# Projection tiles: two products of the high weights in one 512-column matmul

## The chip, the cores and the metric

The kernel runs on one core of a Trainium2 chip. A core has TensorE (PE, matrix products into the accumulation buffer PSUM), VectorE (DVE), ScalarE (ACT) and GpSimd (POOL), which run beside each other and wait on semaphores, and DMA queues that move data (here issued by SyncE, SP). The metric is the device time of one launch in microseconds.

## The reference

One inference step of a two-layer trunk for a prompt of 512 tokens and a sample group of 8 tokens, all in fp32. Width is 2048.

```
layer 0:  h = rmsnorm(x); u, z_p, q, k, v, o, z_m, gates = split(h @ w_in0)      # w_in0: 2048 x 7176
          pooling mixer on u, times silu(z_p); mLSTM (4 heads of 256) on q, k, v, times sigmoid(o), silu(z_m)
          x = x + concat(y_pool, y_m) @ w_out0                                   # 2048 x 2048
layer 1:  h = rmsnorm(x); q, kv_c, kv_s, kv_w, gates, z = split(h @ w_in1)       # 16 heads of 128, 4 kv groups
          three attention branches (compressed blocks, selected blocks, window), gated sum, times silu(z)
          x = x + o @ w_out1
out:      rmsnorm(x), states and new cache rows
```

Most of the arithmetic is in the four products of the 520 tokens with w_in0, w_out0, w_in1 and w_out1.

## The kernel before

**Data.** Activations lie transposed: 128 channels on the partitions, the 520 tokens (512 of the prompt and 8 of the sample) along the free axis, 16 blocks of channels (k). A product in fp32 precision is made from single-pass matmuls (type fp32r) of numbers split in two: x = hi + lo. `HH` and `HL` hold the high and low part of the input, [128, 16, 520] each; `WH` and `WL` those of two tiles of 128 weight columns, [128, 2, 16, 128].

**A projection tile** is 128 output channels by 520 tokens, summed over 16 blocks k. `project` (matmul at L442) issues for each k the three products WH x HH, WH x HL and WL x HH; the low-by-low one is left out. Each product is two matmuls of 260 tokens, one per PSUM bank, so a k-step has six matmuls, and each loads its 128x128 weights anew. All three products of a bank add up in the same 260 columns. Two tiles alternate over two pairs of banks; `project` waits for `proj_read` of the tile that used its banks before, and tells `proj_done`.

**The tiles in order.** One small gate tile (L1223), 16 tiles of the pooling mixer (P), 40 of the mLSTM heads (M, ten per head), the output projection of layer 0 (four tiles by `project`, the first `LEAD` = 2 pairs, and the other twelve by `quick_product`, L670, a scheme with fewer products), the gate tile of layer 1 (`gate_tile`, L459, 48 columns of weights), 56 tiles of layer 1 (A, fourteen per group of heads) and its output projection in the same way. Between the parts of a tile PE does the other work of the layer, in an order written out by hand: transposes, scores, products of the attention.

**Around a tile.** SP loads the weights (L373); ScalarE makes the high half (`split_hi`, L398) once the tile that used the place is done; GpSimd the low half (`split_lo`, L414). VectorE empties the banks with one operation over 520 columns: `empty0` (L520, L522) in layer 0; L715 in the output projections, which adds the residual; L2291 and L2435 in layer 1. In layer 1 the tiles j = 0, 1, 2, 3, 6, 8 of a group are rotated: ScalarE first copies the two halves of the partitions swapped into `RS` (L1850, L1851), and VectorE reads the banks in L2310 and L2311. Gate tiles j = 10 to 13 all use banks 2 and 3 and are emptied inside the attention loop at every fourth of its 16 turns (L2435). The loop's softmax exponentials are L1863 on ScalarE, the turn of their results on PE is L1586. `y_lo` (L552) makes the low part of the input of an output projection on VectorE, block by block, and PE waits for it with `h_ready`. Plain f32 matmuls (transposes and attention products) stand in L1282, L1293, L1315, L1611 and L1615.

Of the kernel before, what the change touches and what calls it, by code (L numbers as in the profile page):

```python
# [18 lines left out]
ALU = mybir.AluOpType  # L19
# [7 lines left out]
HALF = TA // 2  # L27
NT = TP // P
# [170 lines left out]
def trunk(nc, I, O):  # L199
    ctx = ExitStack()  # L200
    with ctx:
# [22 lines left out]
        with nc.sbuf_tensor("h_hi", [P, KT, TA], F32R) as HH, nc.sbuf_tensor("h_lo", [P, KT, TA], F32R) as HL:  # L224
            pass
        FINAL = sb("final_rows", [P, 2 * KT * TA])
# [191 lines left out]
        def project(pe, t, h_need=None, part=(0, KT), bank=None, between=None, tell=False, order=range(KT), far=False):  # L418
# [14 lines left out]
            m = 48 if isinstance(t.n, int) and t.n == G1_BASE else P  # L433
            for at in range(*part):
                k = order[at]
                if at == KT // 2 and between is not None:
                    between()
                if h_need is not None and at % 2 == 0:
                    pe.wait_ge(S["h_ready"], h_need + at + 2)
                for x, (w, h) in enumerate(((WH, HH), (WH, HL), (WL, HH))):  # L440
                    for c in range(2):
                        mm = nc.tensor.matmul(PS[0:m, bank + c, 0:HALF], lhsT=w[:, t.w, k, 0:m],  # L442
                                              rhs=h[:, k, c * HALF:(c + 1) * HALF],
                                              start=(at == 0 and x == 0), stop=(at == KT - 1 and x == 2))
                if tell and at < KT - 1:
                    mm.then_inc(S["k_read"], 1)
            if part[1] == KT:
                mm.then_inc(S["proj_done"], 1)

# [18 lines left out]
        def ps2(t, q=slice(0, P)):  # L468
            return PS[q, 2 * t.p:2 * t.p + 2, 0:HALF]
# [46 lines left out]
        def empty0(dve, t, out, scale=None):  # L516

            dve.wait_ge(S["proj_done"], t.n + 1)
# [188 lines left out]
        def out_dve(dve, own, r, base, late=None):  # L707

            def empty(i, j):
                t = Tile(base, 2 * i + j)  # L710
                dve.wait_ge(S["proj_done"], t.n + 1)
                dve.wait_ge(S[f"x_res{j}"], (i + 8 * r + 1) * 16)
                of = ps2(t) if i == 0 else ps_pair(4 + 2 * t.p) if i < LEAD else ps_pair(
# [966 lines left out]
        def _(act):  # L1680
# [127 lines left out]
            for g in range(4):  # L1808
# [14 lines left out]
                for j in range(10):  # L1823
# [20 lines left out]
                    act.wait_ge(S["proj_done"], t.n + 1)  # L1844
                    if j not in (4, 5, 7, 9):

# [96 lines left out]
        def _(dve):  # L1943
# [54 lines left out]
            empty0(dve, Tile(P_BASE, 0), S0b["ub"][:, 0, 16:536])  # L1998
# [29 lines left out]
            for g in range(4):  # L2028
# [3 lines left out]
                if g:  # L2032
                    empty0(dve, t0, ub[:, 0, 16:536])
                empty0(dve, t1, ub[:, 1, 16:536])
# [23 lines left out]
                empty0(dve, t2, zt[:, 0])  # L2058
                empty0(dve, t3, zt[:, 1])
# [12 lines left out]
            for h in range(4):  # L2072
# [9 lines left out]
                for j in range(4):  # L2082
                    empty0(dve, Tile(M_BASE, j, h, 10), S0["kT" if j >= 2 else "qT"][:, j % 2],
# [6 lines left out]
                empty0(dve, Tile(M_BASE, 4, h, 10), vT[:, 0])  # L2090
# [6 lines left out]
                for i in range(NT):  # L2097
# [10 lines left out]
                    if i == 0:  # L2108
                        empty0(dve, Tile(M_BASE, 5, h, 10), vT[:, 1])
# [46 lines left out]
                for j in range(2):  # L2156
                    empty0(dve, Tile(M_BASE, 6 + j, h, 10), vT[:, j])
# [17 lines left out]
                empty0(dve, Tile(M_BASE, 8, h, 10), kT[:, 0])  # L2175
# [11 lines left out]
                empty0(dve, Tile(M_BASE, 9, h, 10), kT[:, 1])  # L2187
# [18 lines left out]
            TT(halves(XR[0:48, 0]), ps2(t, slice(0, 48)), halves(r1[0:48]), ALU.mult).then_inc(proj_read[t.p], 1)  # L2206
# [18 lines left out]
            for g in range(4):  # L2225
# [23 lines left out]
                for j in range(10):  # L2249
# [170 lines left out]
                for n in range(16):  # L2420
# [100 lines left out]
```

## Time and profile before

| | |
|---|---|
| median of the timed runs | 2135.51 us (2134.84 to 2136.41) |
| span of the profiled execution | 2133.5 us |
| mean granted clock of PE | 0.997 of 2.4 GHz |
| busy: PE, DVE, ACT, POOL | 99%, 52%, 36%, 29% |
| chain that ended last, by engine | PE 92%, DVE 5%, ACT 1%, issue 1% |

Lines of a timeline give the start in us, the time until the group's last end in us, engine, line, operation, what it writes and reads, and the number of instructions merged (x2); idle time of the engine before it and what ended it stand in brackets. PEld is TensorE's loading of weights, which overlaps its matmuls. Matmuls are pipelined: one lasts longer in the profile than the distance to the next.

### The profile page before, as it was taken

What the parts mean: (1) busy time and instruction counts of PE and PEld (TensorE: products, weight loads), DVE (VectorE), ACT (ScalarE), POOL (GpSimd) and SP (SyncE); (2) the same over time, 40 slices, a digit from 0 to 9 for tenths busy, and PEclk for the clock granted to TensorE, in tenths of its full rate; (3) what the DMA queues carried; (4) which work ended last, traced back from release to release, by engine and by line L of the source; (5) the groups of instructions that cost most, each with busy time, mean ns of one, the idle gap of its engine ahead of it and who ended that gap; (6) DMA issues with size and microseconds to landing.
All of it is one profiled execution on the core that took longest, in us unless ns stands there. A gap on an engine that the chain in (4) does not pass through costs nothing.

```text
span 2133.5 us, 43258 instructions
## 1 busy us (share of the span) xinstructions
PE 2103.8 (99%) x17683; PEld 1999.6 (94%) x17683; DVE 1107.6 (52%) x2036; ACT 771.5 (36%) x1091; POOL 618.7 (29%) x472
## 2 busy tenths in 40 slices
PE   7999999999999999999999999999999999999998
PEld 7999999989999899998998998999999998999998
DVE  6422325235152369885246532664337642568886
ACT  5311123233232353463234322442234422346554
POOL 2444443424434240004330243214331242212000
PEclk9999999999999999999999999999999999999999
DMA  7333555637447334556554345353545246342344
GB/s 257 97 86 103 157 154 119 201 109 188 144 107 215 109 95 140 145 139 199 147 134 113 98 109 150 99 144 81 153 115 138 81 116 167 90 135 71 108 126 135
DMA packets 455914, 281.43 MB, mean 132 GB/s; under 512 B 19640, under 2 KB 446200, under 8 KB 454419
## 3 DMA queue, kind: packets, MB, share of 16 engines
q1 hardware_dynamic: 455723, 278.73, 47.2%
q8 instruction: 139, 2.28, 0.5%
q14 instruction: 52, 0.43, 0.1%
HBM read 249.87 MB, written 45.99 MB: 139 GB/s over the span
## 4 chain that ended last, share of the span: by engine, by line
PE 92%; DVE 5%; ACT 1%; issue 1%; DMA 0%; SPq 0%; DVEq 0%; ACTq 0%
PE ps L442 61%; PE ps L670 11%; PE ps L1513 3%; PE ps L1611 2%; PE ps L1586 2%; PE ps L1615 2%; PE ps L1412 1%; PE ps L1547 1%; PE ps L1338 1%; PE ps L1437 1%; PE ps L1282 1%; DVE h_lo L536 1%; DVE h_lo L552 1%; PE ps L1265 1%; PE ps L1347 1%
## 5 line engine op out<-in xcount | busy, mean ns | idle before, releaser
L414 POOL TENSOR_TENSOR w_lo<-w_raw,w_hi 128x512 fp32r<-128x512 f32 (+1 forms) x468 | 618.5, 1354 | 1333.5 <-ACT w_hi L398 995.6
L442 PE MATMUL ps<-h_hi,w_hi 128*128 128x260 f32 x3840 | 802.4, 290 | 5.5 <-DVE h_lo L552 5.4
L442 PE MATMUL ps<-h_hi,w_lo 128*128 128x260 f32 x3840 | 774.1, 283 | 0.0
L442 PE MATMUL ps<-h_lo,w_hi 128*128 128x260 f32 x3840 | 772.4, 283 | 0.0
L442 PEld LDWEIGHTS ps<-h_hi,w_hi 128*128 128x128 f32 x3840 | 596.4, 189 | 29.3 <-issue 17.0
L442 PEld LDWEIGHTS ps<-h_hi,w_lo 128*128 128x128 f32 x3840 | 592.2, 189 | 0.0
L442 PEld LDWEIGHTS ps<-h_lo,w_hi 128*128 128x128 f32 x3840 | 591.2, 188 | 0.0
L398 ACT ACTIVATE w_hi<-w_raw 128x2048 fp32r<-128x2048 f32 x108 | 205.9, 1907 | 534.4 <-PE ps L442 515.4
L520 DVE TENSOR_TENSOR scratch<-ps,rstd 128x520 f32<-128x520 f32 x48 | 33.6, 700 | 266.1 <-PE ps L442 265.5
L1863 ACT ACTIVATE scratch<-ps,scratch 128x128 f32<-128x128 f32 (+3 forms) x128 | 66.4, 524 | 126.2 <-DVE scratch L2343 125.8
L670 PE MATMUL ps<-h_hi,w_hi 128*128 128x260 f32 x384 | 108.5, 282 | 0.2 <-issue 0.2
L670 PE MATMUL ps<-h_lo,w_hi 128*128 128x260 f32 x384 | 108.4, 282 | 0.0
L670 PE MATMUL ps<-h_hi,w_lo 128*128 128x260 f32 x384 | 108.3, 282 | 0.0
L1850 ACT ACTIVATE rstd<-ps 64x520 f32<-64x520 f32 x24 | 14.5, 603 | 207.2 <-PE ps L442 207.2
L1513 PE MATMUL ps<-scratch 128*128 128x128 f32 (+3 forms) x256 | 80.0, 435 | 0.0
L670 PEld LDWEIGHTS ps<-h_hi,w_hi 128*128 128x128 f32 x384 | 72.3, 188 | 0.5 <-issue 0.3
L670 PEld LDWEIGHTS ps<-h_lo,w_hi 128*128 128x128 f32 x384 | 72.3, 188 | 0.0
L670 PEld LDWEIGHTS ps<-h_hi,w_lo 128*128 128x128 f32 x384 | 72.2, 188 | 0.0
L670 PE MATMUL ps<-quick_ab,w_hi 128*128 128x260 f32 x384 | 70.2, 284 | 0.6 <-DVE w_lo L624 0.6
L2310 DVE TENSOR_TENSOR scratch<-ps,scratch 128x520 f32<-128x520 f32 x16 | 11.2, 700 | 113.8 <-ACT rstd L1851 113.8
L2228 DVE COPY scratch<-ps 128x512 f32<-128x512 f32 x32 | 22.1, 691 | 80.8 <-PE ps L1412 75.4
L597 ACT ACTIVATE w_hi<-w_unsplit 128x1024 fp32r<-128x1024 f32 x36 | 38.0, 1061 | 66.2 <-DVE w_unsplit L606 59.2
(412 smaller groups left out, 2685.0 us busy)
## 6 DMA issues: line engine op xcount, KB each, us to landing
w_raw<-in_w_in SPq DMA_DIRECT2D x113, 1024.0 KB, 5.8
w_raw<-in_w_out SPq DMA_DIRECT2D x48, 512.0 KB, 5.4
scratch<-in_cache_kv_sel SPq DMA_DIRECT2D x256, 64.0 KB, 1.9
scratch<-in_cache_kv_win SPq DMA_DIRECT2D x128, 128.0 KB, 2.5
scratch<-in_cache_kv_cmp SPq DMA_DIRECT2D x256, 64.0 KB, 2.0
out_kvw_s<-in_cache_kv_win SPq DMA_DIRECT2D x24, 512.0 KB
x_scratch<-xy SPq DMA_DIRECT2D x2, 4160.0 KB, 14.4
x_res<-x_scratch SPq DMA_DIRECT2D x32, 260.0 KB, 2.8
```

The lines of the kernel that those rows point to most:

```text
L398: nc.scalar.activation(WH[:, t.w, :, n], WR[:, t.p, :, n], ACT.Copy).then_inc(S["w_hi"], 1); own.done("w_hi")
L414: ins = nc.gpsimd.tensor_tensor(WL[:, t.w, k:k + 4, 0:n], WR[:, t.p, k:k + 4, 0:n], WH[:, t.w, k:k + 4, 0:n].bitcast(F32), ALU.subtract)
L442: mm = nc.tensor.matmul(PS[0:m, bank + c, 0:HALF], lhsT=w[:, t.w, k, 0:m], rhs=h[:, k, c * HALF:(c + 1) * HALF], start=(at == 0 and x == 0 ...
L520: ins = nc.vector.tensor_tensor(halves(out), ps2(t), halves(RS[:]), ALU.mult)
L597: nc.scalar.activation(WH[:, a, k], of, ACT.Copy).then_inc(S["q_hi"], 1)
L670: mm = nc.tensor.matmul(PS[:, bank, 0:HALF], lhsT=w[:, a, kk], rhs=h[:, y], start=(x in (0, 1, 3) and y == 0 and z == 0), stop=(y == 7 and ...
L1513: mm = M(PS[:, r, 0:(i + 1) * P], lhsT=qt[:, jj, i * P:(i + 1) * P], rhs=kT[:, r, 0:(i + 1) * P], start=True, stop=True)
L1586: mm = T(PS[:, 4 + r, s * P:(s + 1) * P], pr[:, 2 * (n % 2) + r, s * P:(s + 1) * P], ident)
L1611: M(PS[:, to, 0:P], lhsT=pt[:, 0, s * P:(s + 1) * P], rhs=vr[:, 0, s * P:(s + 1) * P], start=(s == 0), stop=(s == i))
L1615: M(PS[:, to, P:2 * P], lhsT=pt[:, 1, s * P:(s + 1) * P], rhs=vr[:, 1, s * P:(s + 1) * P], start=False, stop=(s == i), skip_group_check=True)
L1863: ins = A(pr[:, 2 * (n % 2) + r, 0:L], PS[:, r, 0:L], ACT.Exp, bias=S1["st"][:, 4 + n % 2, r:r + 1], scale=SCALE, accum_out=S1["st"][:, n ...
L2228: CP(pt[:, 1], PS[:, 7, :]).then_inc(S["d_kb"], 1); own.done("d_kb")
```

## The change

`HH` and `HL` become the two halves of one tensor `HB` [128, 2, 16, 520], low part first. In a k-step the high weights now pass one matmul of 512 columns: the low part of tokens 0 to 255 and behind it the high part of the same tokens, into one whole bank, side by side. The low weights pass the high part of tokens 0 to 255 into the bank's second half (256 columns). Tokens 256 to 519 take three matmuls of 264 columns in the next bank, as before. So a k-step has five matmuls where it had six.

The sums of tokens 0 to 255 are now in two pieces. Before a tile is emptied, `add_low` on VectorE copies the low piece to SBUF and adds it onto the high piece in PSUM, and tells `low_added`; the 520 columns that are then read (`across`) lie in one stretch over the bank border. In the rotated tiles ScalarE waits for `low_added` in place of `proj_done`. In the tiles emptied at L2291, and the gate tiles, the addition stands behind the wait for `a_rowT`. `quick_product` and `gate_tile` keep their matmuls.

```diff
 HALF = TA // 2
+WIDE = 256
...
 
-        with nc.sbuf_tensor("h_hi", [P, KT, TA], F32R) as HH, nc.sbuf_tensor("h_lo", [P, KT, TA], F32R) as HL:
+        with nc.sbuf_tensor("h_both", [P, 2, KT, TA], F32R) as HB:
             pass
...
                     pe.wait_ge(proj_read[t.p], t.m - far)
                     between()
                 if h_need is not None and at % 2 == 0:
                     pe.wait_ge(S["h_ready"], h_need + at + 2)
+                nc.tensor.matmul(PS[:, bank, 0:2 * WIDE], lhsT=WH[:, t.w, k], rhs=HB[:, :, k, 0:WIDE],
+                                 start=(at == 0), stop=False)
                 for x, (w, h) in enumerate(((WH, HH), (WH, HL), (WL, HH))):
-                    for c in range(2):
-                        mm = nc.tensor.matmul(PS[0:m, bank + c, 0:HALF], lhsT=w[:, t.w, k, 0:m],
-                                              rhs=h[:, k, c * HALF:(c + 1) * HALF],
-                                              start=(at == 0 and x == 0), stop=(at == KT - 1 and x == 2))
+                    mm = nc.tensor.matmul(PS[:, bank + 1, 0:TA - WIDE], lhsT=w[:, t.w, k], rhs=h[:, k, WIDE:TA],
+                                          start=(at == 0 and x == 0), stop=(at == KT - 1 and x == 2))
+                mm = nc.tensor.matmul(PS[:, bank, WIDE:2 * WIDE], lhsT=WL[:, t.w, k], rhs=HH[:, k, 0:WIDE],
+                                      start=False, stop=(at == KT - 1))
                 if tell and at < KT - 1:
                     mm.then_inc(S["k_read"], 1)
             if part[1] == KT:
                 mm.then_inc(S["proj_done"], 1)
+
+        def across(bank, q=slice(0, P)):
+
+            flat = PS[q].rearrange("p a b -> p (a b)")
+            at = bank * 512 + WIDE
+            return flat[:, at:at + TA].rearrange("p (a b) -> p a b", b=HALF)
+
+        def add_low(dve, own, t, bank, low):
+
+            dve.wait_ge(S["proj_done"], t.n + 1)
+            own.step(nc.vector.tensor_copy(low, PS[:, bank, 0:WIDE]))
+            high = PS[:, bank, WIDE:2 * WIDE]
+            nc.vector.tensor_tensor(high, high, low, ALU.add).then_inc(S["low_added"], 1); own.done("low_added")
 
...
         def ps2(t, q=slice(0, P)):
-            return PS[q, 2 * t.p:2 * t.p + 2, 0:HALF]
+            return across(2 * t.p, q)
...
-        def empty0(dve, t, out, scale=None):
-
-            dve.wait_ge(S["proj_done"], t.n + 1)
+        def empty0(dve, own, t, out, scale=None):
+
+            add_low(dve, own, t, 2 * t.p, out[:, 0:WIDE])
...
             def empty(i, j):
                 t = Tile(base, 2 * i + j)
-                dve.wait_ge(S["proj_done"], t.n + 1)
+                if i < LEAD:
+                    add_low(dve, own, t, 2 * t.p + 4 * i, XY[:, 2 * i + j, 0:WIDE])
+                else:
+                    dve.wait_ge(S["proj_done"], t.n + 1)
                 dve.wait_ge(S[f"x_res{j}"], (i + 8 * r + 1) * 16)
-                of = ps2(t) if i == 0 else ps_pair(4 + 2 * t.p) if i < LEAD else ps_pair(
+                of = across(2 * t.p + 4 * i) if i < LEAD else ps_pair(
                     (Pair(r, i - LEAD).a, Pair(r, i - LEAD).b)[j])
                 nc.vector.tensor_tensor(halves(XY[:, 2 * i + j, :]), of, halves(XR[:, j]), ALU.add).then_inc(proj_read[t.p], 1)
...
-                    act.wait_ge(S["proj_done"], t.n + 1)
                     if j not in (4, 5, 7, 9):
+                        act.wait_ge(S["low_added"], t.n - 13)
...
-            TT(halves(XR[0:48, 0]), ps2(t, slice(0, 48)), halves(r1[0:48]), ALU.mult).then_inc(proj_read[t.p], 1)
+            TT(halves(XR[0:48, 0]), ps_pair(2 * t.p, slice(0, 48)), halves(r1[0:48]), ALU.mult).then_inc(proj_read[t.p], 1)
...
                     if x in (0, 1, 3, 5):
-                        dve.wait_ge(S["proj_done"], t.n + 1)
                         if x >= 3:
                             dve.wait_ge(S["a_rowT"], 6 * g + x // 2)
+                        add_low(dve, own, t, 2 * t.p, XR[:, (0, 1, None, 0, None, 1)[x], 0:WIDE])
+                    else:
+                        add_low(dve, own, t, 2 * t.p, RS[:, 0:WIDE])
+                    if x in (0, 1, 3, 5):
                         TT(halves(XR[:, (0, 1, None, 0, None, 1)[x]]), ps2(t), halves(r1), ALU.mult
                            ).then_inc(proj_read[t.p], 1)
                         dve.wait_ge(proj_read[t.p], t.m + 1)
...
                             t = Tile(A_BASE, 10 + jj, g, 14)
-                            dve.wait_ge(S["proj_done"], t.n + 1)
                             dve.wait_ge(S["a_rowT"], 6 * g + 6)
-                            TT(halves(XR[:, jj % 2]), PS[:, 2:4, 0:HALF], halves(r1), ALU.mult).then_inc(proj_read[t.p], 1)
+                            add_low(dve, own, t, 2, XR[:, jj % 2, 0:WIDE])
+                            TT(halves(XR[:, jj % 2]), across(2), halves(r1), ALU.mult).then_inc(proj_read[t.p], 1)
                             dve.wait_ge(proj_read[t.p], t.m + 1)
```

In layer 0 each call of `empty0` gets `own` as a further argument.

## Rows read from the trace of the kernel before

**Rows 1.** The page: busy time of an engine, share of the span, instructions.

```profile
PE 2103.8 (99%) x17683; PEld 1999.6 (94%) x17683; DVE 1107.6 (52%) x2036; ACT 771.5 (36%) x1091; POOL 618.7 (29%) x472
```

**Rows 2.** The page: the chain of work that ended last, by line.

```profile
PE ps L442 61%; PE ps L670 11%; PE ps L1513 3%; PE ps L1611 2%; PE ps L1586 2%; PE ps L1615 2%; PE ps L1412 1%; PE ps L1547 1%; PE ps L1338 1%; PE ps L1437 1%; PE ps L1282 1%; DVE h_lo L536 1%; DVE h_lo L552 1%; PE ps L1265 1%; PE ps L1347 1%
```

**Rows 3.** Waits of PE: who waited for whom, us in total, times, longest.

```profile
PE ps L442 <- DVE h_lo L552: 5.4, 4, 3.1
```

**Rows 4.** The page's groups: line, operation, count, busy us, mean ns of one.

```profile
L442 PE MATMUL ps<-h_hi,w_hi 128*128 128x260 f32 x3840 | 802.4, 290 | 5.5 <-DVE h_lo L552 5.4
```

**Rows 5.** Timeline of PE inside a tile of layer 1, first and last row.

```profile
1231.16 0.40 PE L442 MATMUL ps<-h_hi,w_hi 128*128 128x260 f32 x2
...
1238.85 0.40 PE L442 MATMUL ps<-h_hi,w_lo 128*128 128x260 f32 x2
```

**Rows 6.** Timeline of PE in the first output projection, at half clock.

```profile
790.05 0.64 PE L442 MATMUL ps<-h_hi,w_hi 128*128 128x260 f32 x2
...
792.22 0.64 PE L442 MATMUL ps<-h_hi,w_lo 128*128 128x260 f32 x2
```

**Rows 7.** Windows: PE, PEld, DVE, ACT, POOL busy (instructions), granted clock, DMA share, GB/s.

```profile
790.00:792.00 2.00, 2.00 (x11) 2.00 (x10) 1.76 (x4) 0.00 (x0) 0.00 (x0) 0.50 1.15 337
...
970.00:1944.00 974.00, 971.96 (x8566) 899.74 (x8565) 480.61 (x1215) 347.45 (x614) 290.55 (x224) 1.00 0.45 120
```

**Rows 8.** Timeline: plain f32 matmuls of 512 and of 128 columns.

```profile
307.45 0.19 PEld L1282 LDWEIGHTS ps<-scratch 128*128 128x128 f32 x1 [0.24 <-issue]
307.88 0.19 PEld L1282 LDWEIGHTS ps<-scratch 128*128 128x128 f32 x1 [0.24 <-issue]
...
1379.77 1.06 PE L1611 MATMUL ps<-scratch 128*128 128x128 f32 x8
...
1380.66 1.06 PE L1615 MATMUL ps<-scratch 128*128 128x128 f32 x8
```

**Rows 9.** Timeline of PE in the gate tile: weights of 48 columns.

```profile
957.79 0.28 PE L459 MATMUL ps<-h_hi,w_hi 128*48 128x260 f32 x1
...
960.16 0.28 PE L459 MATMUL ps<-h_hi,w_lo 128*48 128x260 f32 x1
```

**Rows 10.** Groups by shape on DVE: count, busy us, mean ns, idle before.

```profile
L646 DVE TENSOR_TENSOR ps<-ps,scratch 128x260 f32<-128x260 f32 x12 | 5.2, 436 | 10.6 <-PE ps L670 10.5
...
L2424 DVE COPY scratch<-ps 128x256 f32<-128x256 f32 x16 | 6.8, 424 | 0.8
```

**Rows 11.** Timeline: low weights of a tile on POOL, the tile's start on PE.

```profile
1243.28 5.47 POOL L414 TENSOR_TENSOR w_lo<-w_raw,w_hi 128x512 fp32r<-128x512 f32 x4 [6.02 <-ACT w_hi L398]
...
1251.33 0.40 PE L442 MATMUL ps<-h_hi,w_hi 128*128 128x260 f32 x2
```

**Rows 12.** Timeline of the attention loop: exponentials and their turn on PE.

```profile
1386.06 0.46 ACT L1863 ACTIVATE scratch<-ps,scratch 128x256 f32<-128x256 f32 x1
...
1387.74 0.49 PE L1586 MATMUL ps<-c_common,scratch 128*128 128x128 f32 x3
```

**Rows 13.** Timeline at the start of layer 0's output projection.

```profile
778.52 0.70 DVE L520 TENSOR_TENSOR scratch<-ps,rstd 128x520 f32<-128x520 f32 x1
...
788.28 0.51 PE L442 MATMUL ps<-h_hi,w_hi 128*128 128x260 f32 x2 [3.14 <-DVE h_lo L552]
```

**Rows 14.** Timeline before the first quick product.

```profile
825.11 0.70 DVE L715 TENSOR_TENSOR xy<-ps,x_res 128x520 f32<-128x520 f32 x1
...
827.73 1.22 DVE L624 TENSOR_TENSOR w_lo<-w_raw,w_hi 128x1024 fp32r<-128x1024 f32 x1 [1.92 <-ACT w_hi L597]
...
829.01 0.39 PE L670 MATMUL ps<-h_hi,w_hi 128*128 128x260 f32 x1
```

**Rows 15.** Timeline of PE at the start of layer 1's output projection.

```profile
1955.92 0.51 PE L442 MATMUL ps<-h_hi,w_hi 128*128 128x260 f32 x2 [1.12 <-DVE h_lo L552]
```

**Rows 16.** Timeline of an mLSTM head: its sixth tile emptied, then turned.

```profile
311.14 0.70 DVE L520 TENSOR_TENSOR scratch<-ps,rstd 128x520 f32<-128x520 f32 x1 [0.70 <-PE ps L442]
...
312.83 0.66 PE L1315 MATMUL ps<-c_common,scratch 128*128 128x128 f32 x4
```

More of the change, by code:

```diff
@@ L222, in trunk @@
         PS = ctx.enter_context(nc.psum_tensor("ps", [P, 8, 512], F32))
-        with nc.sbuf_tensor("h_hi", [P, KT, TA], F32R) as HH, nc.sbuf_tensor("h_lo", [P, KT, TA], F32R) as HL:
+        with nc.sbuf_tensor("h_both", [P, 2, KT, TA], F32R) as HB:
             pass
+        HL, HH = HB[:, 0], HB[:, 1]
         FINAL = sb("final_rows", [P, 2 * KT * TA])
@@ L432, in project @@
             bank = 2 * t.p + 4 * far if bank is None else bank
-            m = 48 if isinstance(t.n, int) and t.n == G1_BASE else P
             for at in range(*part):
@@ L1997, in _ @@
             dve.wait_ge(proj_read[0], 1)
-            empty0(dve, Tile(P_BASE, 0), S0b["ub"][:, 0, 16:536])
+            empty0(dve, own, Tile(P_BASE, 0), S0b["ub"][:, 0, 16:536])
             dve.wait_ge(S["small_in"], 16 * 4)
@@ L2032, in _ @@
                 if g:
-                    empty0(dve, t0, ub[:, 0, 16:536])
-                empty0(dve, t1, ub[:, 1, 16:536])
+                    empty0(dve, own, t0, ub[:, 0, 16:536])
+                empty0(dve, own, t1, ub[:, 1, 16:536])
                 if g:
@@ L2057, in _ @@
                     ).then_inc(S["pl_ready"], 1); own.done("pl_ready")
-                empty0(dve, t2, zt[:, 0])
-                empty0(dve, t3, zt[:, 1])
+                empty0(dve, own, t2, zt[:, 0])
+                empty0(dve, own, t3, zt[:, 1])
                 dve.wait_ge(S["pl_mm"], g + 1)
@@ L2082, in _ @@
                 for j in range(4):
-                    empty0(dve, Tile(M_BASE, j, h, 10), S0["kT" if j >= 2 else "qT"][:, j % 2],
+                    empty0(dve, own, Tile(M_BASE, j, h, 10), S0["kT" if j >= 2 else "qT"][:, j % 2],
                            HD ** -0.5 if j >= 2 else None)
@@ L2089, in _ @@
                 TT(PD[:, :, 8:16], qT[:, :, TP:TA], nTh, ALU.mult).then_inc(S["prod_or_cmp_in"], 1); own.done("prod_or_cmp_in")
-                empty0(dve, Tile(M_BASE, 4, h, 10), vT[:, 0])
+                empty0(dve, own, Tile(M_BASE, 4, h, 10), vT[:, 0])
                 dve.wait_ge(S["m_rowT"], 3 * h + 1)
@@ L2108, in _ @@
                     if i == 0:
-                        empty0(dve, Tile(M_BASE, 5, h, 10), vT[:, 1])
+                        empty0(dve, own, Tile(M_BASE, 5, h, 10), vT[:, 1])
                         dve.wait_ge(S["m_qc"], h * 4 + 4)
@@ L2156, in _ @@
                 for j in range(2):
-                    empty0(dve, Tile(M_BASE, 6 + j, h, 10), vT[:, j])
+                    empty0(dve, own, Tile(M_BASE, 6 + j, h, 10), vT[:, j])
                     dve.wait_ge(S["gate_on"], 9 + 4 * h + j + 1)
@@ L2174, in _ @@
                     new_states()
-                empty0(dve, Tile(M_BASE, 8, h, 10), kT[:, 0])
+                empty0(dve, own, Tile(M_BASE, 8, h, 10), kT[:, 0])
                 dve.wait_ge(S["squares_or_spread"], h + 1)
@@ L2186, in _ @@
                     y_lo(dve, own, 0, range(7))
-                empty0(dve, Tile(M_BASE, 9, h, 10), kT[:, 1])
+                empty0(dve, own, Tile(M_BASE, 9, h, 10), kT[:, 1])
                 if h == 3:
```

## The prediction

> **What bounds the kernel now.** The first view is the page's busy table: TensorE (PE) is busy for 99% of the span [rows 1]. A busy matmul engine need not run at its peak, so the chain of work that ended last comes next: 61% of the span is one line, L442, the matmuls of `project` [rows 2]. PE hardly ever waits: most for VectorE at that line, and those waits are 5.4 us, in four pieces [rows 3]. So a change pays here only if PE spends less time inside its own stream, and it costs whatever VectorE's new work puts in front of PE.
>
> The third view says what one matmul of that stream costs. L442 has three groups of 3840 matmuls, of which one stands [rows 4]; a tile is 16 k-steps of six, so there are 11520/96 = 120 tiles and 1920 k-steps. The mean of 290 ns is the latency of one in a pipeline; the cost is the distance between starts. In an undisturbed stretch 64 starts lie between 1231.16 and 1238.85: 7.69/64 = 120.2 ns for 260 columns [rows 5], at a granted clock of 1.00 [rows 7]. The same line at a granted clock of 0.50, the 1.2 GHz level [rows 7], shows ten starts in 792.22 - 790.05 = 2.17 us, 217 ns each [rows 6], which is 260 columns at one per clock and nothing else. At 2.4 GHz the columns alone would then take 108.5 ns, so 120.2 - 108.5 = 11.7 ns of each matmul at the full clock is not columns.
>
> **What the change removes.** It streams the same columns: 6 x 260 = 1560 before, 512 + 3 x 264 + 256 = 1560 after. One matmul and its weight load of six disappear per k-step. If the 11.7 ns belongs to the instruction, a k-step loses 11.7 of 720 ns, and 1920 x 11.7 ns = 22.5 us. If it goes with the columns, the saving is zero. No row shows a single-pass matmul of another width, so these are the two ends. I take the upper one, from the nearest rows: the plain f32 matmuls on the same engine stand (1380.66 - 1379.77)/8 = 0.111 us apart at 128 columns and 307.88 - 307.45 = 0.43 us at 512 [rows 8]. At two clocks a column that would be 107 and 427 ns, so what is left over is 3 to 4 ns however wide the matmul. A cost that did not grow with width in the one kind probably does not in the other.
>
> The weight load is not where the 11.7 ns sits: with 48 weight columns in place of 128 the same 260-column matmuls stand (960.16 - 957.79)/20 = 118.5 ns apart [rows 9]. So the load's share is 1.7 ns at most. Nor is the new order on the banks a cost: three 264-column matmuls now follow each other into one bank, where halves alternated; the gate tile of those same rows sends all of a half's matmuls into one bank, at the same 118.5 ns.
>
> The Trainium skill's page "TensorE: Matmul & The Clock Gate", section "Back-to-back issue gap", speaks against this change: it gives a warm gap of N/2.4 + 2.5 ns, so merging two matmuls would save 2.5 ns. By the page the k-steps would give back an estimated 1920 x 2.5 = 4.8 us in place of 22.5. Its gap for 260 columns would be 110.8 ns; the 120.2 ns measured here does not agree, so something more is in these matmuls, and what kind of thing is the open question.
>
> **What the change adds on VectorE.** Each of the 120 tiles gets `add_low`: a copy of 256 columns from PSUM (a 128x256 copy takes 424 ns) and an addition back into PSUM (436 ns for 128x260) [rows 10]. With about 35 ns after each that is 0.93 us, 112 us in all; VectorE goes from 1108 [rows 1] to about 1219 us. It is not the bound: in layer 1's stretch before the output it is busy 481 of 974 us [rows 7]. The 0.93 us matters only where a chain runs tile, evacuation, PE.
>
> Most tiles have cover. A tile's two banks are wanted again one tile, 96 x 120.2 ns = 11.5 us, later. In the rotated tiles of layer 1 ScalarE now waits for the addition, and behind that wait are queued its two swapped copies and the next weight split, then GpSimd's: there the low weights are ready at 1243.28 + 5.47 = 1248.75, and the tile that needs them starts at 1251.33; 2.6 us of room take 0.93 [rows 11]. In the attention loop the evacuation of a gate tile has a later turn's softmax behind it on VectorE: its exponentials end at 1386.06 + 0.46 = 1386.52, and PE takes them up at 1387.74, 1.2 us of room [rows 12]. Without that cover it would cost 0.93 us for each of 16 such tiles.
>
> Four places have no cover. (1) At the start of layer 0's output projection PE waits 3.14 us for the low part of the input, and the chain before it on VectorE runs without a gap from the evacuation at 778.52: +0.93 us [rows 13]. (2) Before the first quick product VectorE empties a tile (825.11), ScalarE squares it and splits weights, VectorE makes their low part (827.73 to 828.95) and PE starts on it at 829.01: +0.93 us [rows 14]. (3) Layer 1's output projection waits for low input too, the longer of two times 1.12 us, behind the last gate tile: +0.93 us [rows 15]. (4) In each of four mLSTM heads PE transposes the sixth tile 0.99 us after its evacuation ended (311.84, 312.83) [rows 16]; 0.93 plus a semaphore just overruns that, between 0 and 0.5 us a head, and I take 0.3: 1.2 us. With 0.5 us for the attention loop the losses are 4.5 us; their bounds are 0, if everything is hidden, and 8.
>
> **Sum.** The profiled execution spans 2133.5 us; the median of the timed runs, 2135.51, has 2 us more around it, which the change leaves alone. 2135.5 - 22.5 + 4.5 = **2117.5 us**, 0.8% less. VectorE's wait at the output projections is next late; its own range is 2113 (no losses) to 2124 (losses 8 us, and a saving of 10.0 ns, the 11.7 less the load's 1.7). PE's idle stretch at 785 to 788 us, followed here by half clock, may grow or shift: about 1.7 us either way.
>
> **The rivals.** *The saving does not appear* (0.25): either the time goes with the columns (120.2/260 = 0.462 ns each), or the wide matmul, whose input lies in two separate stretches of 256, pays the start cost twice and so does not do what it says. For it: 11.7 ns is three times what f32 shows, so it may be a different thing, such as a supply of input that keeps up at half clock and not at full. Against it: the f32 rows. What remains is VectorE's cost: 2135.5 + 4.5 = 2140, between 2136 and 2143. The page's 2.5 ns lead there too: 2140 less the estimate above. *Half of it appears* (0.12): 1920 x 5.9 = 11.3 us, 2128.7. *VectorE becomes the wait* (0.06), the case on the other side: the attention loop's 1.2 us of room closes because ScalarE's SiLU on the evacuated tile is also later, and each of the 16 gate tiles puts 0.93 us on PE; without the saving that is 2140 + 15 = 2155. It decides once the room is under 0.93 us, and the time is slower if less than 12 us of the saving comes. *The narrow matmul drops out of the single pass* (0.04): no row has one under 260 columns, and an f32 matmul of 256 takes twice the clocks, so the last matmul of a k-step could take some 108 ns more, 1920 x 0.108 = 207 us, 2325. It decides from some 9 ns more on that matmul.
>
> **How the numbers follow.** The forecast has 0.53. A measurement of this kernel can tell about 0.2%, 4.3 us: 2131.2 and 2139.8 are the borders. Faster: the forecast and most of the half case, 0.61. Same: the rest of that, half of the case without saving and the attention case with the full saving (2132), 0.20. Slower: the other half and the two bad cases, 0.19. The range 2112 to 2141 takes the forecast, the half case and most of the case without saving, about 0.83; below it only a saving greater than the 11.7 ns would lie.
>
> **What would show it.** In the changed kernel's timeline a k-step should take about 708 ns: the wide matmul some 225 ns to the next start, the 264-column ones 122, the 256-column one 118. By the columns the wide one takes 237 and the k-step stays at 720. VectorE should show 120 copies and 120 additions of 128x256 at about 430 ns each, PE's waits for VectorE at L442's place should grow from 5.4 to some 7 us, and its busy share stay at 99%. The forecast falls if the wide matmul takes 237 ns or more, or if PE shows new waits in the attention loop.

## The result, and the profile after

The changed kernel takes 2144.36 us (median of 4 runs, 2144.15 to 2144.93) against 2135.32 of the kernel before beside it: a ratio of 1.0043, 95% interval 1.0029 to 1.0057. It is slower by 0.4%, where 2117.5 was forecast, and 3.4 us above the range. The saving came out at under half of its forecast size, and the losses at nearly four times theirs.

The page of the changed kernel, busy time by engine, and the chain that ended last, by engine:

```profile
PE 2098.8 (98%) x15763; PEld 1904.7 (89%) x15763; DVE 1226.8 (57%) x2276; ACT 770.6 (36%) x1091; POOL 618.8 (29%) x472
...
PE 86%; DVE 9%; ACT 2%; issue 1%; DMA 1%; SPq 0%; DVEq 0%; ACTq 0%
```

The 1920 matmuls less are there (17683 to 15763 against [rows 1]), and so are 240 instructions more on VectorE (2036 to 2276) with 119 us more of its time. TensorE's busy share hardly moved, so the next view is what it waits for, in us in total, times and longest:

```profile
PE ps L686 <- DVE w_lo L640: 5.4, 2, 5.0
PE ps L1456 <- DVE scratch L2247: 4.8, 4, 1.2
PE ps L441 <- DVE h_both L568: 3.9, 2, 2.2
...
PE ps L1474 <- DVE scratch L2348: 2.6, 4, 0.6
PE ps L1555 <- DVE scratch L2383: 1.6, 1, 1.6
PE ps L1419 <- DVE scratch L2252: 1.6, 4, 0.4
```

The wait at `project` fell from the 5.4 us of [rows 3] to 3.9. In its place stand a wait before the first quick product (L686, 5.0 us) and three that come four times each, once in every head group of layer 1 (L1456, L1474, L1419). The 1.6 us at L1555 do not come on top: that wait ends at 1957.80, inside the first tile of layer 1's output projection, in place of two waits of the kernel before, 0.82 us to 1953.09 and 1.12 to 1955.92 (the second is [rows 15]). Of the three the kernel before has one, in the same view:

```profile
PE ps L1437 <- DVE scratch L2228: 0.7, 4, 0.2
```

That is TensorE's scoring of the keys, 0.7 us in four pieces where the changed kernel has 4.8.

Now the stream itself. Timeline of TensorE in the changed kernel: one k-step, and the first row of two tiles that follow each other (start, duration, line):

```profile
1237.31 0.40 PE L441 MATMUL ps<-h_both,w_hi 128*128 128x512 f32 x1
1237.54 0.41 PE L444 MATMUL ps<-h_both,w_hi 128*128 128x264 f32 x2
1237.79 0.28 PE L444 MATMUL ps<-h_both,w_lo 128*128 128x264 f32 x1
1237.91 0.28 PE L446 MATMUL ps<-h_both,w_lo 128*128 128x256 f32 x1
1238.03 0.40 PE L441 MATMUL ps<-h_both,w_hi 128*128 128x512 f32 x1
...
1240.89 0.39 PE L441 MATMUL ps<-h_both,w_hi 128*128 128x512 f32 x1
...
1252.33 0.39 PE L441 MATMUL ps<-h_both,w_hi 128*128 128x512 f32 x1
```

The wide matmul has 0.23 us to the next start, the three of 264 columns 0.37 together, the last 0.12. A tile is 1252.33 - 1240.89 = 11.44 us, 715.0 ns a k-step; the 120.2 ns of [rows 5] made 721. Averaged over eight undisturbed tiles the wide one takes 234.0 ns, the 264-column ones 119.8, 121.0 and 121.8, the last 118.4. The saving is 5.8 ns a k-step (720.8 to 715.0), not 11.7.

The place before the first quick product, changed kernel, timelines of VectorE and TensorE, and then a window of TensorE (from and to, length, busy time, granted clock, DMA share, GB/s):

```profile
810.69 0.42 DVE L462 COPY xy<-ps 128x256 f32<-128x256 f32 x1
811.15 0.43 DVE L464 TENSOR_TENSOR ps<-ps,xy 128x256 f32<-128x256 f32 x1
...
817.80 0.42 DVE L462 COPY xy<-ps 128x256 f32<-128x256 f32 x1
...
822.56 0.42 DVE L462 COPY xy<-ps 128x256 f32<-128x256 f32 x1
...
826.09 1.22 DVE L640 TENSOR_TENSOR w_lo<-w_raw,w_hi 128x1024 fp32r<-128x1024 f32 x1 [1.91 <-ACT w_hi L613]
...
827.37 0.80 PE L686 MATMUL ps<-h_both,w_hi 128*128 128x260 f32 x2 [5.02 <-DVE w_lo L640]
```

```profile
826.00:832.00 6.00, 4.63 (x21) 0.50 0.05 19
```

The new step, a copy and an addition, stands three times on the chain that the forecast charged once. The quick product starts at 827.37 where it started at 829.01 [rows 14], but TensorE had been there 5.02 us earlier, and after the idle time it runs at a granted clock of 0.50, the 1.2 GHz level. The kernel before has its half-clock stretch at 790 to 792 [rows 7], after its wait at the projection's start; here that stretch is gone from there, and one stands at the quick product.

The same kind of row in a head group of layer 1, changed kernel, timelines of VectorE and TensorE:

```profile
1264.04 0.42 DVE L462 COPY rstd<-ps 128x256 f32<-128x256 f32 x1 [5.11 <-PE ps L446]
1264.50 0.43 DVE L464 TENSOR_TENSOR ps<-ps,rstd 128x256 f32<-128x256 f32 x1
1266.33 0.70 DVE L2332 TENSOR_TENSOR scratch<-ps,scratch 128x520 f32<-128x520 f32 x1 [1.39 <-ACT rstd L1870]
...
1271.22 0.18 DVE L2342 COPY scratch<-scratch 128x32 f32<-128x32 f32 x1
1271.43 0.69 DVE L2247 COPY scratch<-ps 128x512 f32<-128x512 f32 x1
...
1272.27 0.64 PE L1456 MATMUL ps<-scratch 128*32 128x256 f32 x8 [1.23 <-DVE scratch L2247]
```

From the end of the tile to TensorE's scoring of the keys there is one chain: the new step, ScalarE's swapped copies that now wait for it, the rotation, the query's copy and, behind all of that in VectorE's queue, the keys' copy (L2247). Nothing in it has room.

### The profile page after: what moved, and what is told of

It reads as the page before. It is cut to its first block, busy times and chain, and to the rows that moved or that the text cites. A ratio compares the mean times of both kernels' runs of the same rounds, so it can differ in the third digit from the quotient of the medians.

```text
span 2142.4 us, 39674 instructions
## 1 busy us (share of the span) xinstructions
PE 2098.8 (98%) x15763; PEld 1904.7 (89%) x15763; DVE 1226.8 (57%) x2276; ACT 770.6 (36%) x1091; POOL 618.8 (29%) x472
## 4 chain that ended last, share of the span: by engine, by line
PE 86%; DVE 9%; ACT 2%; issue 1%; DMA 1%; SPq 0%; DVEq 0%; ACTq 0%
PE ps L444 29%; PE ps L441 19%; PE ps L446 10%; PE ps L686 9%; PE ps L1532 3%; PE ps L1605 2%; PE ps L1630 2%; PE ps L1634 1%; PE ps L1431 1%; PE ps L1566 1%; PE ps L1357 1%; DVE w_lo L640 1%; PE ps L1301 1%; DVE h_both L568 1%; PE ps L1456 1%
## 5 line engine op out<-in xcount | busy, mean ns | idle before, releaser
L444 PEld LDWEIGHTS ps<-h_both,w_hi 128*128 128x128 f32 x3840 | 723.3, 188 | 94.2 <-issue 4.8
L441 PE MATMUL ps<-h_both,w_hi 128*128 128x512 f32 x1920 | 788.2, 411 | 4.1 <-DVE h_both L568 3.9
L444 PE MATMUL ps<-h_both,w_hi 128*128 128x264 f32 x3840 | 776.7, 284 | 0.0
L444 PE MATMUL ps<-h_both,w_lo 128*128 128x264 f32 x1920 | 545.5, 284 | 0.0
L446 PE MATMUL ps<-h_both,w_lo 128*128 128x256 f32 x1920 | 538.8, 281 | 0.0
L441 PEld LDWEIGHTS ps<-h_both,w_hi 128*128 128x128 f32 x1920 | 361.6, 188 | 20.9 <-issue 13.0
L446 PEld LDWEIGHTS ps<-h_both,w_lo 128*128 128x128 f32 x1920 | 361.6, 188 | 0.0
L444 PEld LDWEIGHTS ps<-h_both,w_lo 128*128 128x128 f32 x1920 | 361.4, 188 | 0.0
L462 DVE COPY scratch<-ps 128x256 f32<-128x256 f32 x56 | 23.8, 425 | 313.3 <-PE ps L446 312.8
L686 PE MATMUL ps<-h_both,w_hi 128*128 128x260 f32 x768 | 141.3, 285 | 5.6 <-DVE w_lo L640 5.0
L686 PEld LDWEIGHTS ps<-h_both,w_hi 128*128 128x128 f32 x768 | 120.1, 191 | 5.9 <-DVE w_lo L640 5.2
L686 PE MATMUL ps<-h_both,w_lo 128*128 128x260 f32 x384 | 109.4, 285 | 0.0
L1869 ACT ACTIVATE rstd<-ps 64x520 f32<-64x520 f32 x24 | 14.4, 602 | 214.5 <-DVE ps L464 214.5
L686 PEld LDWEIGHTS ps<-h_both,w_lo 128*128 128x128 f32 x384 | 73.4, 191 | 0.0
L686 PE MATMUL ps<-quick_ab,w_hi 128*128 128x260 f32 x384 | 70.2, 284 | 0.3 <-DVE w_lo L640 0.3
L686 PEld LDWEIGHTS ps<-quick_ab,w_hi 128*128 128x128 f32 x384 | 59.1, 189 | 0.5 <-DVE w_lo L640 0.5
```

The source lines that it names most:

```text
L441: nc.tensor.matmul(PS[:, bank, 0:2 * WIDE], lhsT=WH[:, t.w, k], rhs=HB[:, :, k, 0:WIDE], start=(at == 0), stop=False)
L444: mm = nc.tensor.matmul(PS[:, bank + 1, 0:TA - WIDE], lhsT=w[:, t.w, k], rhs=h[:, k, WIDE:TA], start=(at == 0 and x == 0), stop=(at == KT ...
L446: mm = nc.tensor.matmul(PS[:, bank, WIDE:2 * WIDE], lhsT=WL[:, t.w, k], rhs=HH[:, k, 0:WIDE], start=False, stop=(at == KT - 1))
L462: own.step(nc.vector.tensor_copy(low, PS[:, bank, 0:WIDE]))
L686: mm = nc.tensor.matmul(PS[:, bank, 0:HALF], lhsT=w[:, a, kk], rhs=h[:, y], start=(x in (0, 1, 3) and y == 0 and z == 0), stop=(y == 7 and ...
```

## The experiments

**Each half of the change alone.** The theory: a k-step saves 5.8 ns and VectorE's step costs more than that saves. The rival: the forecast's prices hold and TensorE's new form is itself disturbed.

```diff
 (after, without the step)
         def add_low(dve, own, t, bank, low):
             dve.wait_ge(S["proj_done"], t.n + 1)
-            own.step(nc.vector.tensor_copy(low, PS[:, bank, 0:WIDE]))
-            high = PS[:, bank, WIDE:2 * WIDE]
-            nc.vector.tensor_tensor(high, high, low, ALU.add)...
...
-                        act.wait_ge(S["low_added"], t.n - 13)
+                        act.wait_ge(S["proj_done"], t.n + 1)
```

> The changed kernel with TensorE's five matmuls per k-step as they are, and without the copy and the addition on VectorE: the sums of the low input of the first 256 tokens are never added, so the output lacks them; every evacuation waits only for the last matmul of its tile. Theory A (the columns set the time, a k-step saves 5.75 ns, and VectorE's added step costs more than that): 1920 x 5.75 ns = 11.0 us off, so about 2124 us, 0.995 of the kernel before. Theory B (a k-step saves the forecast 11.7 ns, and the trace's 5.75 ns is a slower stretch of this one profile): 2113 us, 0.9895. Theory C (TensorE's new form is itself what costs, by waits for its buffers or by the clock): 2135 us or more, 1.000 or above. A and B say that the waits of TensorE for score keys, new keys, rows of keys and the two projections' first tiles go back to the sizes of before (all waits together about 22 us).

Measured: 2126.81 us, ratio 0.9961 (0.9947 to 0.9975). The second kernel has the six matmuls of before and the step of the changed one, with a maximum in place of the addition:

```diff
 (before, with a step of the same size, and ScalarE's wait for it)
+            own.step(nc.vector.tensor_copy(low, PS[:, bank, 0:WIDE]))
+            high = PS[:, bank, 0:WIDE]
+            nc.vector.tensor_tensor(high, high, low, ALU.max).then_inc(S["low_added"], 1); own.done("low_added")
```

> The kernel before with its six matmuls of 260 columns per k-step, and on VectorE ahead of every evacuation that the change touches the copy of 256 columns and a second pass of the same size over the same PSUM columns (a maximum with the copy, which leaves the values as they are), with the wait of ScalarE that the change adds. The forecast's list (output projection of layer 0 0.93, first quick product 0.93, output projection of layer 1 0.93, memory heads 1.2, attention loop 0.5) gives 2135 + 4.5 = 2140 us, 1.002. Theory A (VectorE's step also delays the keys' copy, the gated product and the key rows behind it in each of the four head groups of layer 1, about 10 us, and comes several times on VectorE's chain before the first quick product, about 5 to 6): 2135 + 19 = 2154 us, between 1.007 and 1.010. If the changed kernel's loss lies in its matmuls, it is 2135 to 2137 us.

Measured: 2152.04 us, ratio 1.0075 (1.0059 to 1.0092). Its waits of TensorE:

```profile
PE ps L443 <- DVE h_lo L560: 5.0, 3, 2.2
PE ps L1448 <- DVE scratch L2239: 4.6, 4, 1.1
PE ps L678 <- DVE w_lo L632: 3.4, 2, 2.8
...
PE ps L1466 <- DVE scratch L2340: 2.4, 4, 0.6
PE ps L1547 <- DVE scratch L2375: 1.6, 1, 1.6
PE ps L1411 <- DVE scratch L2244: 1.6, 4, 0.4
```

The same waits stand at the same places without any wide matmul: they belong to VectorE's step, and the rival falls. The halves account for nearly the whole: 2135.4 - 8.6 + 16.6 = 2143.4, against 2144.4.

**Where the step costs.** From the traces, the start of a tile less its start in the kernel before, in us (the last three columns are the kernels further down):

| tile | changed | TensorE's half | VectorE's half | leads narrow | key tiles narrow | both narrow |
|---|---|---|---|---|---|---|
| first of layer 0's output projection | -5.5 | -4.8 | +0.1 | -5.1 | -4.6 | -5.1 |
| first of layer 1's head groups | -0.3 | -4.9 | +3.9 | -5.0 | +0.5 | -4.3 |
| first of the second group | +1.3 | -5.7 | +6.2 | -3.6 | -0.3 | -4.9 |
| first of the fourth group | +4.8 | -7.3 | +11.2 | -0.1 | -0.8 | -5.7 |
| first of layer 1's output projection | +6.9 | -8.2 | +14.0 | +1.6 | -1.2 | -5.9 |
| end of the span | +9.0 | -8.6 | +16.2 | +2.7 | +0.9 | -4.7 |

The column of VectorE's half reads: nothing over the first 56 tiles, the four memory heads among them; 3.8 us in layer 0's output projection; 10.1 in layer 1's head groups, (11.2 - 6.2)/2 = 2.5 each from the second on; 2.2 in layer 1's output projection. TensorE's half shows where 1920 x 5.8 = 11.1 us shrink to 8.6: the first 56 tiles bring 4.8, the 56 of the head groups, which other matmuls cut into many short pieces, only 8.2 - 4.9 = 3.3. Why a k-step saves less there was not tested.

**Taking the step from the places that pay.** Three kernels keep the old form, without a step on VectorE, for chosen tiles:

```diff
+NARROW = tuple(b + i for b in (57, 130) for i in range(4))        # the leads of both output projections
+NARROW = tuple(74 + 14 * g + j for g in range(4) for j in (3, 6, 8, 9))    # the key tiles
...
+                if isinstance(t.n, int) and t.n in NARROW:
+                    for x, (w, h) in enumerate(((WH, HH), (WH, HL), (WL, HH))):
+                        for c in range(2):
+                            mm = nc.tensor.matmul(PS[:, bank + c, 0:HALF], lhsT=w[:, t.w, k],
+                                                  rhs=h[:, k, c * HALF:(c + 1) * HALF], ...
```

> The changed kernel, but the four leading tiles of each output projection (8 of 120) keep the six 260-column matmuls of before and have no step on VectorE. If VectorE's chain to the first quick product and at the two projections' ends costs what the trace of the changed kernel shows tile by tile (about 6 us in layer 0, 2 to 2.5 in layer 1), and 8 x 0.092 = 0.7 us of the saving is given back: 2144.4 - 8.2 + 0.7 = 2137 us, ratio 1.001. If the halved clock and the wait there belong to TensorE's arriving earlier and not to VectorE's step, it stays at 2143 to 2145.

Measured: 2138.34 us, 1.0011 (1.0002 to 1.0021): 6.0 us come back. The wait before the quick product is 0.6 us.

> The changed kernel, but in each of the four head groups of layer 1 the tiles 3, 6, 8 and 9 (16 of 120) keep the six 260-column matmuls and have no step on VectorE. If the keys' copy, the key rows, the gated product and the entry of the attention loop wait behind these four steps (0.95 + 0.63 + 0.96 + 0.2 us a group by the tile-by-tile differences), 4 x 2.5 to 2.7 = 10 to 11 us come back and 16 x 0.092 = 1.5 are given up: about 2144.4 - 10.4 + 1.5 = 2135.5 us, ratio 1.000; TensorE's waits for score keys and new keys fall from 7.4 to about 1.5 us. If the delay only moves to the next tile's step, it stays above 2140.

Measured: 2135.74 us, 1.0000 (0.9990 to 1.0009): 8.6 us come back.

> Both together: 24 of 120 tiles keep the old form, 96 the new one. If the two groups of losses are separate and are most of what VectorE's step costs: 2144.4 - 18.6 + 2.2 = 2128 us, ratio 0.9966, faster than both kernels; PE's saving on 96 tiles is 96 x 0.092 = 8.8 us. If further waits appear where these are gone: 2132 to 2140.

Measured: 2129.95 us, 0.9973 (0.9962 to 0.9983), faster than both kernels. 14.4 us come back, nearly the 6.0 + 8.6 of the two alone, so the losses are separate. Its waits of TensorE at these places:

```profile
PE ps L1569 <- DVE scratch L2400: 1.6, 1, 1.6
...
PE ps L700 <- DVE w_lo L654: 0.8, 2, 0.6
PE ps L1470 <- DVE scratch L2264: 0.8, 4, 0.2
```

The wait before the quick product went from 5.4 to 0.8 us and the one for the keys from 4.8 to 0.8; 96 of the 120 tiles keep the wide matmul. What is still lost shows in the last two rows of the table: the kernel is 5.9 us ahead at the start of layer 1's output projection, and its second tile starts only 4.7 ahead. In the first of these tiles TensorE waits 1.6 us (L1569, the changed kernel's L1555) behind the last gate tile's step, which this kernel keeps, and from 1944 to 1948 the granted clock is 0.71 on average, where the kernel before shows 1.00 all through that tile.

**What the 11.7 ns is.** Is it paid per stretch of input, per column or per matmul? First the wide matmul's input, as one stretch and as four:

```diff
-                nc.tensor.matmul(PS[:, bank, 0:2 * WIDE], lhsT=WH[:, t.w, k], rhs=HB[:, :, k, 0:WIDE],
+ (one)          nc.tensor.matmul(PS[:, bank, 0:2 * WIDE], lhsT=WH[:, t.w, k], rhs=HB[:, 1, k, 0:2 * WIDE],
+ (four)         rhs=HB[:, 1, k].rearrange("p (a b) -> p a b", b=TA // 4)[:, :, 0:WIDE // 2],
```

> As the kernel without VectorE's step, but the wide matmul reads its 512 columns as one unbroken stretch of the high input instead of two stretches of 256 from high and low: its products are wrong, its size is the same. Theory 'per stretch' (what a matmul costs over its columns is paid at the start of each stretch of the input): the wide matmul falls from 233.9 to about 225 ns, a k-step from 715 to 706. Theory 'columns' (0.457 ns a column, nearly nothing per instruction): 233 to 235 ns as before, k-step 715.

> As the kernel without VectorE's step, but the wide matmul reads its 512 columns as four stretches of 128 with two columns between them, all from the high input: its products are wrong, its size is the same. One unbroken stretch already left it at 234.0 ns, so theory 'columns' says 233 to 235 ns and a k-step of 715. If short stretches cost a start after all, the wide matmul takes 245 ns or more.

Timeline of TensorE, the first row of two tiles that follow each other, with one stretch and then with four:

```profile
1234.07 0.39 PE L441 MATMUL ps<-h_both,w_hi 128*128 128x512 f32 x1
...
1245.51 0.39 PE L441 MATMUL ps<-h_both,w_hi 128*128 128x512 f32 x1
```

```profile
1238.02 0.40 PE L441 MATMUL ps<-h_both,w_hi 128*128 128x512 f32 x1
...
1249.53 0.40 PE L441 MATMUL ps<-h_both,w_hi 128*128 128x512 f32 x1
```

One stretch leaves a tile at 11.44 us, the same as two: the second stretch costs nothing. Four make it 11.51, 719 ns a k-step. The wide matmul itself takes 234.5 ns, as the columns have it; the 4 ns, which neither theory had, stand at its neighbours. So two stretches are free and four are not.

Then widths, in the 56 tiles of the head groups:

```diff
+                    if kind == 0:
+                        for x, (w, h, b, c) in enumerate(((WH, HH, 0, 0), (WH, HL, 1, 0), (WL, HH, 0, 0))):
+                            mm = nc.tensor.matmul(PS[:, bank + b, c:c + 512], lhsT=w[:, t.w, k], rhs=h[:, k, 0:512], ...
+ (kinds 1 to 3: four of 384, six of 256, eight of 192)
```

> The kernel without VectorE's step, with the 56 tiles of layer 1's head groups cut another way: each k-step passes 1536 columns of one unbroken stretch each, in turn from tile to tile as 3 matmuls of 512, 4 of 384, 6 of 256 or 8 of 192 columns, with wrong products. Theory 'columns' (0.457 ns a column, nearly nothing per instruction): 512 columns 234, 384 176, 256 117, 192 88 ns, and every k-step 702 ns. Theory 'start' (11.7 ns per matmul over columns at 0.4167 ns, as the forecast had it): 225, 172, 118 and 92 ns, k-steps 675, 687, 710 and 734. Theory 'mixed' (5.8 ns per matmul, 0.44 ns a column, from the two kernels' k-steps of six and five matmuls): 231, 175, 118, 90 ns, k-steps 693, 699, 711, 723. A column count from which a matmul leaves the single pass would show as twice or four times that.

Timeline of TensorE, first and last row of a tile of each kind (a row stands for as many matmuls as its x says, by the start of the first):

```profile
1245.13 0.65 PE L445 MATMUL ps<-h_both,w_hi 128*128 128x512 f32 x2
...
1256.10 0.39 PE L445 MATMUL ps<-h_both,w_lo 128*128 128x512 f32 x1
...
981.51 0.69 PE L450 MATMUL ps<-h_both,w_hi 128*128 128x384 f32 x3
...
992.57 0.34 PE L450 MATMUL ps<-h_both,w_lo 128*128 128x384 f32 x1
...
992.74 0.64 PE L455 MATMUL ps<-h_both,w_hi 128*128 128x256 f32 x4
...
1003.81 0.40 PE L455 MATMUL ps<-h_both,w_lo 128*128 128x256 f32 x2
...
1004.05 0.69 PE L460 MATMUL ps<-h_both,w_hi 128*128 128x192 f32 x5
...
1018.10 0.39 PE L460 MATMUL ps<-h_both,w_lo 128*128 128x192 f32 x2
```

Over 47, 63, 94 and 126 intervals that is 233.4, 175.6, 117.8 and 111.5 ns; over whole tiles, with the starts to the nanosecond, 233.31, 175.19, 117.84 and 111.48. From 256 to 512 columns the step is (233.31 - 117.84)/256 = 0.451 ns a column, and 117.84 - 115.47 = 2.4 ns remain per matmul. At 192 columns this would be 89, and the row shows 111.5: a floor, which no theory had. A last kernel asks what the floor is, with six matmuls a k-step of four kinds:

```diff
+                    elif kind == 1:
+                        for x, (w, h, b) in enumerate(six):
+                            mm = nc.tensor.matmul(PS[0:48, bank + b, 0:192], lhsT=w[:, t.w, k, 0:48], rhs=h[:, k, 0:192], ...
+ (the others with all 128 weight columns: 192, 128 and 240 columns)
```

> The kernel without VectorE's step, with fourteen of the sixteen k-steps of layer 1's head-group tiles cut, in turn from tile to tile, into six matmuls of 192 columns with 128 weight columns, 192 columns with 48 weight columns, 128 columns with 128 weight columns and 240 columns with 128 weight columns; the products are partly wrong. If there is a floor per matmul (the widths run has 111.5 ns at 192 columns, where its law gives 89), 128 columns stand at 111 to 112 ns too and 240 at 111 to 113; if the floor is the load of 128 weight columns, 48 weight columns bring 192 columns down to 89 to 95 ns, and if it is the instruction, they stay at 111. If instead narrow matmuls run at a lower rate per column (0.58 ns), 128 columns take 74 ns and 240 about 139.

Timeline of TensorE, first and last row of a tile: 128 columns, then 192 columns with 48 weight columns:

```profile
990.55 0.56 PE L458 MATMUL ps<-h_both,w_hi 128*128 128x128 f32 x4
...
999.66 0.39 PE L458 MATMUL ps<-h_both,w_lo 128*128 128x128 f32 x2
...
1232.98 0.52 PE L454 MATMUL ps<-h_both,w_hi 128*48 128x192 f32 x4
...
1240.23 0.34 PE L454 MATMUL ps<-h_both,w_lo 128*48 128x192 f32 x2
```

Over 82 intervals each that is 111.1 and 88.4 ns; over whole tiles, with the starts to the nanosecond, 192 columns with 128 weight columns take 111.4 and 240 take 111.9. So the floor goes with the 128 weight columns, as it would if their load set it, and with 48 of them 192 columns lie on the law (89). Fewer weight columns also mean fewer rows of output, 48 in place of 128; no kernel here takes the two apart.

The Trainium skill, page "TensorE: Matmul & The Clock Gate", section "LDWEIGHTS (loading the stationary operand)", gives the load as the weight columns over 1.2, an estimated 106.7 ns for 128; the trace's 111 to 112 is near it. The same page of the Trainium skill, section "Back-to-back issue gap", has 2.5 ns beside the columns for the gap of a single matmul at full clock: the 2.4 here agrees, its 1/2.4 = 0.417 ns a column does not, as these matmuls show 0.451.

What the law leaves over: six matmuls of one size.

> The kernel without VectorE's step, with the 56 tiles of layer 1's head groups cut, in turn from tile to tile, into six matmuls per k-step of 260 columns all from the start of the row, of 264 columns, of 260 columns in two halves as the kernel before has them, and of 256 columns, each contiguous; the products are partly wrong. The law of the widths run (2.4 ns a matmul and 0.451 ns a column from 256 to 512 columns) gives 119.6, 121.4, 119.6 and 117.8 ns, k-steps of 718, 728, 718 and 707. If 260 columns have a price of their own (the kernel before has 120.1 a matmul, 720.8 a k-step, 2.9 over that law), both kinds of 260 come at 720 to 721; if the halves' place in the row has it, only the third kind; if it is what runs beside them, none.

Measured, as (last start less first)/95 of a tile: 260 columns from the row's start (1247.89 - 1236.47)/95 = 120.2, 260 in halves 120.2, 264 columns 122.6, 256 columns 118.1 ns. Both kinds of 260 have the 120.2 of the kernel before, wherever they lie in the row. But the prices of single widths don't add up: 233.3 + 3 x 122.6 + 118.1 = 719.2 would be the changed k-step, and it takes 715.0. The law fits it better: 5 x 2.4 + 1560 x 0.451 = 715.6, and 718.0 for the k-step of before, which takes 720.8. So of the 5.8 ns saved 2.4 are the matmul that disappeared. Of the other 3.4, 2.8 are what six matmuls of 260 columns take above the law, and 0.6 what the mixture takes below it. Six of 264, at 122.6 ns against 121.5, lie above the law too; why a stream of one such width does stays open.

## Why the prediction was wrong

**The k-step.** The step that failed is "A cost that did not grow with width in the one kind probably does not in the other", and with it the term 1920 x 11.7 = 22.5 us. Of the 11.7 ns a matmul of 260 columns has over 108.5, only 2.4 are per matmul; 8.8 go with the columns (260 x 0.451 = 117.3), and 0.5 lie above the law. The wide matmul, forecast at 225 ns, takes 234.0; the k-step takes 715.0, not 708. The half clock misled: 217 ns there is the columns alone [rows 6], and the forecast took it that at full clock the columns alone must set half of it. The f32 rows misled too. Their 0.111 us at 128 columns [rows 8] is the spacing that the last kernel finds for any matmul up to 240 columns behind a load of 128 weight columns; by the forecast's own two clocks a column the 128 columns would take 107 ns, so that row can't tell a floor from a price per column. The doubt that the rivals held against it (three times what f32 shows, "so it may be a different thing") was the better reading. What the thing is stays open: the surcharge per column is missing at half clock (0.83 ns a column) and in the f32 row of 512 columns (0.43 us, 0.84 ns a column), and stands where a column takes about half of that. This would fit the rivals' supply of input that can't keep up at full speed, but no run tests it. "Half of it appears" had the size, 2128.7 where TensorE's half alone gives 2126.8, but no reason for it.

**What the forecast excluded.** Right were: the weight load is hidden at 260 columns (its floor lies below, at 112 ns), and 256 columns stay in the single pass (118.4 ns; 118 was forecast). The rival that two stretches pay a start twice falls, as one stretch takes the same 11.44 us. The order on the banks, which the forecast read from matmuls with 48 weight columns, costs nothing with 128 either. The quick product of the kernel before sends 24 matmuls of 260 columns in a row into one bank; first and last row of such 24, timeline of TensorE in the kernel before:

```profile
841.54 0.40 PE L670 MATMUL ps<-quick_c,w_hi 128*128 128x260 f32 x2
...
844.30 0.29 PE L670 MATMUL ps<-quick_c,w_lo 128*128 128x260 f32 x1
```

That is 2.76/23 = 120.0 ns each, where `project` with its alternating banks takes 120.2.

**VectorE's step.** Its price was right, by the groups of VectorE in the changed kernel (count, busy us, mean ns of one):

```profile
L464 DVE TENSOR_TENSOR ps<-ps,scratch 128x256 f32<-128x256 f32 x56 | 24.2, 432 | 1.9
L462 DVE COPY scratch<-ps 128x256 f32<-128x256 f32 x56 | 23.8, 425 | 313.3 <-PE ps L446 312.8
```

Those are the 436 and 424 of [rows 10]. Its places were not. The step that failed is "Four places have no cover" with 4.5 us, bounds 0 to 8; it costs 16.6.

- Layer 1's head groups cost 10.1 of it. Of them the list had only the gate tiles of the attention loop, with 0.5; the key tiles were not on it, and without the step there 8.6 us come back. The forecast followed who waits for the emptied banks, ScalarE's copies and GpSimd's low weights, and found 2.6 us of room there [rows 11]; that held. It did not ask what stands behind the step in VectorE's own queue: the rotation, the query's copy, the keys' copy. For one of the three places the list of TensorE's waits had the mark: scoring the keys, 0.7 us in four pieces. Where TensorE already waits there is no room for work put ahead of that wait, and of that list the forecast read only the largest line for VectorE [rows 3]. The other two, the rows of keys and the new keys, show no wait before; they had to be found in the queue.
- The first quick product was charged 0.93 us; layer 0's output projection lost 3.8 with VectorE's step alone (0.5 of it by its second tile, 3.3 after that) and 5.3 in the changed kernel against TensorE's half. VectorE runs there without a gap, so each of its three steps counts, not the last one's alone.
- Layer 1's output projection: 0.93 forecast, 2.2 measured, 1.1 at its start and 1.1 later.
- The memory heads: 1.2 forecast, nothing measured. The turns of the attention loop: 0.5 forecast, and no wait grew there. The rival in which VectorE becomes the wait had the right side and the wrong place. Its own border was off as well: with its losses of 19.5 us the time passes 2139.8 when less than 15 us of the saving comes, not 12.

**The sum.** By what was measured, 2135.4 - 8.6 + 16.6 = 2143.4. Both errors point the same way. With the saving alone wrong it would have been 2135.5 - 8.6 + 4.5 = 2131.4, with the losses alone 2135.5 - 22.5 + 16.6 = 2129.6, both inside the range; together they left it.

**The clock.** That the idle stretch at 785 to 788 and its half clock might shift was right: 2.2 us of wait and no half clock there, 5.0 and half clock at the quick product. A second such stretch, which the kernel before doesn't have, follows the wait of 1.6 us in layer 1's output projection (window of TensorE, VectorE and the rest in the changed kernel):

```profile
1960.00:1962.00 2.00, 2.00 (x9) 1.80 (x9) 1.90 (x4) 0.00 (x0) 0.00 (x0) 0.50 0.03 6
```

An estimate of what half clock costs in one profiled execution is TensorE's busy time times what the granted clock lacks to 1, summed over windows of 1 us: 4.7 us in the kernel before, 6.1 in the changed one, 3.0 in TensorE's half, 3.4 in VectorE's half, 3.4 with the leads narrow. So the clock does not make VectorE's 16.6 us, but up to 1.7 of TensorE's 8.6 and 2.7 of the 6.0 that the narrow leads bring back may be its share. No kernel tests it by itself.

## What to carry to other kernels

Before a cost is put on an instruction, look for the same kind of instruction at two sizes, and make sure that neither stands on a floor: here 128 to 240 columns with 128 weight columns all take 111 to 112 ns. For work that is added to an in-order engine, go through all that stands behind it in that queue, and mark every place where the critical engine already waits for that queue, however briefly: work put ahead of such a place has no cover (0.93 us ahead of the keys' wait made 0.2 us into 1.2). Where a step pays in most places and costs in a few that can be named, leave those few as they were: 24 of 120 tiles in the old form turn +9.0 us into -5.6.

## What the runs showed of the hardware that was not expected

- At a granted clock of 1.00 matmuls of this type take 2.4 ns and 0.451 ns a column at 256 and 512 columns; 384 fit (175.2 against 175.6), 260 and 264 lie 0.5 and 1.1 ns above. At the 1.2 GHz level the columns alone set 217 ns for 260. What makes the full clock 8% slower per column than twice that is not known.
- With 128 weight columns no matmul came closer to the next than 111 ns, at 128, 192 or 240 columns; with 48 weight columns 192 columns took 88.4 ns.
- Input in two stretches of 256 costs as much as in one of 512; in four of 128 a k-step is 4 ns longer.
